# Halo scores before the last key job, and the third pair's scores and first bias before the rest of the halo

**Profiler page.** The page is one execution under the profiler, slowest core; times in us unless marked ns, Lnnn a source line. Parts: engine busy times, 40 slices in busy tenths (PEclk is TensorE's granted clock), DMA queues, the critical chain, the costliest instruction groups (busy, mean ns, idle before and its releaser), DMA issues.

```text
span 406.7 us, 8646 instructions; the slowest of 8 cores (402.4 to 406.7 us)
## 1 busy us (share of the span) xinstructions
PE 393.3 (97%) x3551; PEld 370.2 (91%) x3551; DVE 182.7 (45%) x577; ACT 136.9 (34%) x320; POOL 47.3 (12%) x86
## 2 busy tenths in 40 slices
PE   7999999999999999998998999899999999999996
PEld 6999999999999999966786759899999999999986
DVE  2664062223542124458971641467565656100174
ACT  3642764330030002256651224453333323211161
POOL 2330073040010040061220000000000000000000
PEclk9899999999999999999998999999999999999999
DMA  7948903263354159459889916999888888889501
GB/s 182 294 153 207 315 14 106 84 189 116 111 163 140 63 115 300 156 157 262 245 286 324 307 65 201 290 367 349 292 294 288 280 273 268 273 277 315 178 2 53
DMA packets 29318, 84.96 MB, mean 209 GB/s; under 512 B 4004, under 2 KB 11368, under 8 KB 27872
## 3 DMA queue, kind: packets, MB, share of 16 engines
q1 hardware_dynamic: 27552, 75.07, 58.2%
q0 software_dynamic: 1584, 9.34, 7.6%
q10 hardware_dynamic: 144, 0.02, 0.1%
HBM read 82.93 MB, written 1.48 MB: 208 GB/s over the span
## 4 chain that ended last, share of the span: by engine, by line
PE 91%; DVE 4%; DMA 2%; ACT 2%; issue 2%; SPq 0%; DVEq 0%; ACTq 0%
PE pp L1006 34%; PE pp L628 29%; PE pp L699 5%; PE pp L688 4%; PE pp L1017 2%; PE pp L796 2%; PE pp L851 2%; DMA x_in<-in_x_t 2%; PE pp L822 1%; PE pp L831 1%; PE pp L868 1%; PE pp L1027 1%; PE pp L765 1%; PE pp L987 1%; PE pp L777 1%
## 5 line engine op out<-in xcount | busy, mean ns | idle before, releaser
L628 PE MATMUL pp<-x_hi,w_hi 128*128 128x344 f32 (+1 forms) x144 | 46.6, 324 | 0.0
L628 PE MATMUL pp<-x_hi,w_lo 128*128 128x344 f32 (+1 forms) x144 | 46.0, 319 | 0.0
L628 PE MATMUL pp<-x_lo,w_hi 128*128 128x344 f32 (+1 forms) x144 | 45.9, 319 | 0.0
L1006 PE MATMUL pp<-xg,table 128*128 128x134 f32 (+1 forms) x368 | 43.4, 277 | 0.0
L1006 PEld LDWEIGHTS pp<-xg,table 128*128 128x128 f32 x368 | 42.7, 189 | 0.0
L628 PE MATMUL pp<-w_hi,x_hi 128*128 128x256 f32 (+1 forms) x136 | 38.4, 282 | 0.0
L1321 ACT ACTIVATE conv<-up,taps 128x134 f32<-128x134 f32 x44 | 21.7, 499 | 49.2 <-DVE up L1802 49.2
L628 PE MATMUL pp<-w_hi,x_lo 128*128 128x256 f32 (+1 forms) x136 | 38.3, 282 | 0.0
L628 PE MATMUL pp<-w_lo,x_hi 128*128 128x256 f32 (+1 forms) x136 | 38.2, 281 | 0.0
L1181 ACT ACTIVATE probs<-probs,neg_max 128x1024 f32<-128x1024 f32 (+1 forms) x16 | 15.0, 937 | 56.7 <-DVE neg_max L1537 56.7
L1006 PE MATMUL pp<-xg,tw_l 128*128 128x134 f32 (+1 forms) x288 | 33.8, 276 | 0.0
(11 more groups left out here) (281 smaller groups left out, 711.4 us busy)
## 6 DMA issues: line engine op xcount, KB each, us to landing
table<-in_w_up SPq DMA_DIRECT2D x22, 512.0 KB, 5.1
tw_l<-in_w_up SPq DMA_DIRECT2D x16, 512.0 KB, 6.2
w_raw<-in_w_kv SPq DMA_DIRECT2D x20, 256.0 KB, 6.4
x_in<-in_x_rows SPq DMA_DIRECT2D x8, 512.0 KB, 8.7
table<-forget_rows SPq DMA_DIRECT2D x8, 512.0 KB, 6.1
table<-in_w_down SPq DMA_DIRECT2D x8, 512.0 KB, 4.6
x_in<-in_x_t SPq DMA_DIRECT2D x6, 514.0 KB, 8.7
table<-in_w_out SPq DMA_DIRECT2D x6, 512.0 KB, 13.9
```

The lines of the kernel that those rows point to most:

```text
L628: ins = nc.tensor.matmul(out, a[p], b[q], start=first and part == 0, stop=last and part == 2)
L1006: last = nc.tensor.matmul(out, slot_of(i)[:, k, :], moving[:, k, :], start=(first and k == 0), stop=(last_part and k == kn - 1))
```

**Timings so far.**

| what | value |
|---|---|
| time, median of 3 runs | 410.11 us (409.49 to 413.04) |
| the profiled execution's own time | 408.48 us |
| its span, slowest core (5) | 406.7 us |
| spans of all cores | 402.4 to 406.7 us, median of each die 403.1 and 403.2 |
| busy: TensorE, VectorE, ScalarE, GpSimd | 97%, 45%, 34%, 12% |
| chain that ended last | TensorE 91%, VectorE 4%, DMA 2%, ScalarE 2% |

**Task.**

```python
def fox_prompt(q, k, v, logf):        # 8 heads, 4 kv heads
    s = einsum(q, k) * ATTN_SCALE
    s = s + c_t[query] - c_t[key]     # c = cumsum(logf)
    s = where(key_pos <= q_pos, s, NEG_INF)
    o = einsum(softmax(s), v)
def dilated_branch_prompt(q, k, v, window, dil, slopes):   # 8 heads, three (window, dilation)
    s = where(valid, einsum(q, k2) * ATTN_SCALE + bias, NEG_INF)
    m = max(s); e = exp(s - m); l = sum(e)
    return m, l, einsum(e, v2)
# layer_tail: a causal width-3 convolution over the up-projected rows
hcv = conv_b + sum(conv_w[j] * ext[:, j:j + t] for j in range(3))
```

**Change tried.** The last six key jobs use banks 6, 7, 4, 5, 4, 7 instead of 6, 7, 4, 5, 6, 7, which leaves bank 6 free after the first of them. TensorE scores the first five halo blocks before the last key job, then the third pair (units 4 and 5), then the sixth halo block, then it transposes. VectorE biases unit 4 before the halo and unit 5 before it normalises the halo. The copy of unit 1's second half moves from VectorE to ScalarE.

```diff
-LAST_BANKS = [6, 7, 4, 5, 6, 7]
+LAST_BANKS = [6, 7, 4, 5, 4, 7]
...
-    by_act = lambda u, e: not (u % 2 and e) if u < HEADS else u % 2 == 0
+    by_act = lambda u, e: not (u % 2 and e and u > 1) if u < HEADS else u % 2 == 0
...
             def score_halo(blocks):
-                wait_evacuated(pe, JOBS - 1 if KEY_BLOCKS - 1 in blocks else JOBS - 2)
+                wait_evacuated(pe, JOBS - 1 if KEY_BLOCKS - 1 in blocks else JOBS - 4)
...
             job(JOBS - 2)
+            score_halo(range(KEY_BLOCKS - 1))
             job(JOBS - 1)
-            score_halo(range(KEY_BLOCKS - 1))
+            score(2)
+            score_halo(range(KEY_BLOCKS - 1, KEY_BLOCKS))
             turn(0)
-            score_halo(range(KEY_BLOCKS - 1, KEY_BLOCKS))
             turn(1)
-            score(2)
             turn(2)
             turn(3)
             turn_halo()
...
             copied(1, 0)
+            copied(1, 1)
             exp_halo()
             copied(2, 0)
...
             evacuate(JOBS - 1)
+            bias_unit(4)
             bias_halo_unit()
-            copied(1, 1)
+            bias_unit(5)
             normalise_halo()
-            bias_unit(4)
             copied(3, 1)
-            bias_unit(5)
             normalise(4)
             normalise(5)
             bias_unit(6)
```

**Outcome.** Run time went up by 0.79%.

The changed kernel takes 414.05 us (median of 8 runs) beside 411.38 us for the kernel before in as many: 1.0079 of before, 95% interval 1.0046 to 1.0112, so 3.2 us slower (1.9 to 4.6 us). The slowest core (3) of its profiled execution has a span of 414.8 us, the median core of each die 408.8 and 408.5 us, against 406.7, 403.1 and 403.2 us before. The medians include executions in which one die ran slowly as a whole (two of the changed kernel's 8, one of the other 8), every ratio here leaves such executions out, and a later group, in which nearly every execution of every kernel had such a disturbed die, is read by its undisturbed dies alone.

A forecast was written before the change was run, and what follows sets the result against it. TensorE bounds the kernel's end, after a stretch where TensorE, VectorE and ScalarE hand work to each other. The sum was 410.1 + 2.7 = 412.8 us; predicted 412.7 us, range 410.3 to 414.5.

The forecast's parts named there:

- Early halo blocks: On TensorE, five halo blocks and the last key job swap places; it stands at 175.2 us after both, as before.
- The order on VectorE and ScalarE: Unit 4's bias starts at 178.9, the halo's at 180.1, the halo's exponential at 182.0; unit 4's exponential moves 2.9 us later.
- TensorE's idle time: Near 182 us in the changed kernel, TensorE stands idle for about 2.7 us.
- the transpose 2.7 us later: The transpose at 190.59, which waits for a ScalarE copy, starts 2.7 us later; behind it TensorE runs almost without waits.
- some 2 us more: If the clock fell behind TensorE's idle time near 182 us, some 2 us would come on top.
- The way to a time that is not slower: Core 5's 1.63 us stop and low clock belong to the old placement and go: 3.6 us less, 409.2 us.

**Why the prediction was right in direction and short in one term.**

**The cause.** The changed kernel is slower because VectorE adds the bias of unit 4 ahead of the halo's. That bias writes the slot that the first transposes still read, so it waits for them, and everything behind it in the queues of VectorE and ScalarE waits as well; TensorE then stands still for 2.35 us, and behind that its clock falls. With the halo's bias put ahead again and all else left changed, the stretch from the second pair's scores to the end of the second pair's weighing takes 31.4 us instead of 33.6 to 35.1 us (before: 30.3 to 31.8 us). On another chip the median core of undisturbed dies stands at 404.4 us, against 407.5 us in the changed kernel and 404.1 us before. What the stretch keeps over before, some 0.7 us of 3.7 us in its median, belongs to the rest of the change; no run parts that further.

**Early halo blocks: right.** It was said that five halo blocks and the last key job swap places without a price. With that part alone the kernel took 1.0005 of before (0.9972 to 1.0038).

**The order on VectorE and ScalarE: right.** The prediction had unit 4's bias start 15.7 us after the second pair's scores start; it was 15.8 us (186.69 - 170.86). The halo's bias: 16.9 and 17.0 us. The halo's exponential: 18.8 and 19.0 us. The exponential of unit 4: 22.1 and 22.0 us. The early bias bought nothing, as was said. TensorE's idle time, put at about 2.7 us, was 2.35 us. The Trainium skill (TensorE: Matmul & The Clock Gate, Architectural detail: the array is 16× 32×32, not 1× 128×128) says that the queues of ScalarE and VectorE are strictly first in, first out. The trace agrees: a copy whose transposes were done at about 188.8 started at 190.99, right behind the halo's exponential.

**The step that failed: the transpose 2.7 us later, with nothing in the sum for the clock.** The transpose that weighs on the chain was taken from 27.3 us after the second pair's scores to 30.0 us, on the ground that the queues' delay alone reaches it. It came at 30.9 us (201.80 - 170.86), 3.6 us later. The term that was mis-sized is the clock's: it was left out of the sum and named only as a danger, "some 2 us more" if it fell. The prediction was read from core 5, whose clock held in this stretch; on cores 2, 4 and 7 of the same trace it had fallen behind waits of about 1 us, and their stretch took 31.6 to 31.8 us instead of 30.3 to 30.7 us. In the changed kernel it fell on all 8 cores. The fourth pair's scores took 3.68 us instead of 2.00, and VectorE's next bias waited another 1.05 us for them, a wait that the prediction doesn't have. On half the cores the low clock reached into the weighing behind. With 9 matmuls that nobody reads put into the wait, and every useful instruction in its place, the clock held, and the stretch took 32.7 us on six of eight cores. That sets the two terms: 2.0 to 2.4 us for the delay in the queues (from 30.3 to 30.7 us, where the clock held before, to 32.7 us; 2.7 us was said), and 0.9 to 2.4 us for the clock (from 32.7 us to 33.6 to 35.1 us; nothing was in the sum). On the median core they are 2.1 us and 1.6 us.

**The sum: close, partly by luck.** 412.7 us from 410.11 us is 0.6% more; 0.79% was measured (0.46 to 1.12%), and 414.05 us lies inside the range of 410.3 to 414.5 us, near its upper end. The kernel before itself came to 411.38 us in eight runs, 1.3 us over the start of the sum, about as much as 414.05 us lies over the forecast. The median core lost more than the forecast 2.6 us: in the profiled executions 5.6 us, 3.7 us of it in the stretch and 0.4 us behind it (each a difference of medians, so they add up only roughly). That the delay of the stretch reaches the end of the kernel nearly whole was in the prediction, and the trace agrees. Some 1.7 us lie ahead of the change, in a part that is the same in both kernels: the second pair's scores start at 162.2 us on the median core before and at 163.9 us after, on cores that already differ by 2.4 us before. The slowest core of the profiled changed kernel was behind by 7 us at that point, since its row loads landed late and its clock fell behind the wait for them (3.41 us, against 1.2 us on core 1), so it isn't slowest for the change's sake. Why the loads of that core were late isn't shown.

**The way to a time that is not slower: didn't come.** It needed a stop of 1.63 us without a releaser, and the low clock behind it, to belong to the old placement of the work. The stop is in the changed kernel's profiled execution too, on the same core and between the same two matmuls of line 831, 1.26 us long:

```profile
224.74 0.42 PE L831 MATMUL pp<-probs_t,v_b 128*64 128x33 f32 x7 [1.26 <-issue]
```

The clock stayed at 1.00 behind it. A stop of over 1 us came at this place in three more profiled executions, each time on one core: 1.80 us and 1.08 us with the halo's bias first, 1.08 us in the changed kernel run again. So it goes with neither placement. The sum of 409.2 us also needed the slowest core to be the median one.

**What stays open.** The changed kernel with the halo's bias first had its slowest core at 1.0078 of before in four runs, though its median core was only 1.4 us over before's on that chip, and 0.3 us on another. On the other chip the slowest core of an undisturbed die was only 0.4 us over before's (406.9 and 406.5 us). In the profiled one of the four runs the slowest core is the one with the stop of 1.80 us. The other three have no profile, so the gap wasn't settled.

**What to carry to other kernels.**

When an instruction is put ahead of another on an engine that works in order, ask first what it waits for: it hands that wait to all that stands behind it, on the next engine's queue too, and an early start of its own is worth nothing if its consumer stands behind those. A wait of TensorE in a stage whose chain runs through it is to be priced with its clock, also where it is short: here the clock fell behind 2.35 us on 16 cores of 16, and behind about 1 us on 9 of 32. So take what the following matmuls cost at the lower level from a core of the same trace where it fell, as cores 2, 4 and 7 showed here before the change (about 1.2 us on the stretch), and put it in the sum. Before a stop without a releaser is laid to the placement of the work, look for it on every core of every profile at hand.

**What the runs showed of the hardware.**

- The granted clock fell behind a wait of 2.35 us on all 16 profiled cores of the changed kernel, and behind one of 3.41 us on core 3 of it. Behind waits of about 1 us it was mixed: it fell on 3 of 8 cores before, on 5 of 8 with the halo blocks alone moved, and on 1 of 16 with the halo's bias first, whose wait is 1.01 us. Behind one and the same stop it fell at 1.63 us (before) and held at 1.08, 1.08, 1.26 and 1.80 us (four later profiles). So a trace in which it held is no promise for the next core. The two levels show in the windows as 0.50 and 1.00 of full speed, and the fourth pair's scores take 3.40 to 3.79 us in the changed kernel, where the clock fell, and 2.00 us where it held. The Trainium skill (TensorE: Matmul & The Clock Gate, What's actually happening) puts these two levels at 1.2 and 2.4 GHz, and the trace shows the same ratio, 0.50 to 1.00.
- A matmul of 128 x 128 x 128 in f32 shows as two records of about 0.116 us each (34 for 17 matmuls in 3.96 us), so a fill of such matmuls is to be sized at 0.23 us each.
- Nine matmuls that nobody reads, put into the wait of 2.35 us, kept the clock up and gained about 1.8 us on the median core of undisturbed dies (407.5 to 405.7 us).
